# Gathering key pages in pairs along the third and fourth B unit

## The edit

TensorE now raises `s_piece` also in the middle of each of the six pieces of the third and fourth B unit. GpSimd issues the first pair of key pages as before, the next six pairs behind one of these counts each, and the last pair at once after them. The copies of the tails stand at other places among the pairs, and the value pages wait for counts that are higher by six.

```diff
             pe.wait_ge(s_raw, 1)
-            all_tokens(U_B + 2, 3, [lambda i: turn_b(0) if i == 2 * KT + 2 else None])
+            all_tokens(U_B + 2, 3, [lambda i: turn_b(0) if i == 2 * KT + 2 else None], pages=True)
             pe.wait_ge(s_raw, 2)
-            all_tokens(U_B + 3, 0, [lambda i: turn_b(1) if i == 2 * KT else None])
+            all_tokens(U_B + 3, 0, [lambda i: turn_b(1) if i == 2 * KT else None], pages=True)
...
             pool.wait_ge(s_unit, U_B + 2)
-            for n in range(3):
-                key_pages(n)
+            key_pages(0)
             keep_tail(1, 17)
-            for n in range(3, 7):
-                key_pages(n)
+            for n in range(4):
+                pool.wait_ge(s_piece, n + 1)
+                key_pages(1 + n)
             keep_tail(2, 18)
+            for n in range(4, 6):
+                pool.wait_ge(s_piece, n + 1)
+                key_pages(1 + n)
             key_pages(7)
             pool.wait_ge(s_dt, 11)
             pool.dma_start(cum_scr, dtu[:, 0:OWN]).then_inc(s_cumw, 16)
             keep_tail(3, 19)
             pool.wait_ge(s_ktr, 8)
             for n in range(8):
-                pool.wait_ge(s_piece, n + 1)
+                pool.wait_ge(s_piece, 6 + n + 1)
                 load_pages(cache_v, s_vpg, 2 * n, 2 * n + 2)
```

## The computation

```python
def gather_pages(cache, page_table):
    g = cache[page_table]
    return g.reshape(page_table.shape[0], page_table.shape[1] * PAGE_SIZE, SB_KV_HEADS, SB_HEAD_DIM)

attend = functools.partial(sb_decode,
                           k_past=gather_pages(cache_k[layer], page_table),
                           v_past=gather_pages(cache_v[layer], page_table))
```

## The kernel as it stood

| | kernel before |
|---|---|
| median of 3 runs | 686.28 us |
| profiled execution | 685.46 us |
| its span, slowest core (5) | 683.7 us |
| its fastest core (2) | 672.1 us |
| TensorE matmul busy | 662.8 us (97%) |
| VectorE busy | 358.7 us (52%) |
| ScalarE busy | 305.4 us (45%) |
| GpSimd busy | 236.1 us (35%) |
| chain that ended last | TensorE 92%, "issue" 1% |

### Its profile

The page is one execution under the profiler, slowest core; times in us unless marked ns, Lnnn a source line. Parts: engine busy times, 40 slices in busy tenths (PEclk is TensorE's granted clock), DMA queues, the critical chain, the costliest instruction groups (busy, mean ns, idle before and its releaser), DMA issues.

```text
span 683.7 us, 12726 instructions; the slowest of 8 cores (672.1 to 683.7 us)
## 1 busy us (share of the span) xinstructions
PE 662.8 (97%) x5240; PEld 632.4 (92%) x5240; DVE 358.7 (52%) x553; ACT 305.4 (45%) x527; POOL 236.1 (35%) x328
## 2 busy tenths in 40 slices
PE   7996999999999999999999999999999999999994
PEld 5885998999989999999999999999999999999994
DVE  3464863125988887888878887875112042000013
ACT  4371423217686666678766667676110033110001
POOL 0053302423154665565455655553101122220011
PEclk9997999999999999999999999999999999999998
DMA  8662461328122212222222112227999998999820
GB/s 235 211 187 76 111 215 38 117 64 179 62 78 82 64 38 78 82 82 82 72 77 82 36 63 82 82 82 223 329 337 338 294 283 275 297 284 307 268 84 32
DMA packets 36553, 102.65 MB, mean 150 GB/s; under 512 B 4976, under 2 KB 12688, under 8 KB 36496
## 3 DMA queue, kind: packets, MB, share of 16 engines
q1 hardware_dynamic: 27472, 92.37, 42.6%
q10 hardware_dynamic: 6912, 4.20, 3.1%
q0 software_dynamic: 2112, 5.27, 2.7%
HBM read 98.83 MB, written 2.99 MB: 149 GB/s over the span
## 4 chain that ended last, share of the span: by engine, by line
PE 92%; DVE 2%; ACT 2%; DMA 1%; issue 1%; SPq 0%; DVEq 0%
PE PS L730 29%; PE PS L398 14%; PE PS L400 13%; PE PS L399 13%; PE PS L437 7%; PE PS L443 5%; PE PS L650 4%; PE PS L636 2%; PE PS L619 2%; DMA work<-x 1%; PE PS L599 1%; ACT work L800 1%; PE PS L519 1%; PE PS L601 1%; PE PS L424 1%
## 5 line engine op out<-in xcount | busy, mean ns | idle before, releaser
L398 PE MATMUL PS<-xh,wh 128*128 128x342 f32 x576 | 192.0, 333 | 2.2 <-DVE xl L1141 1.8
L400 PE MATMUL PS<-xh,wl 128*128 128x342 f32 x576 | 185.0, 321 | 4.2 <-issue 4.2
L399 PE MATMUL PS<-xl,wh 128*128 128x342 f32 x576 | 184.8, 321 | 0.4 <-issue 0.3
L800 ACT ACTIVATE work<-work 128x1024 f32<-128x1024 f32 (+5 forms) x82 | 77.4, 946 | 128.9 <-DVE work L1361 71.0
L398 PEld LDWEIGHTS PS<-xh,wh 128*128 128x128 f32 x576 | 109.1, 189 | 17.5 <-issue 17.4
L400 PEld LDWEIGHTS PS<-xh,wl 128*128 128x128 f32 x576 | 109.2, 190 | 4.6 <-issue 4.6
L399 PEld LDWEIGHTS PS<-xl,wh 128*128 128x128 f32 x576 | 109.4, 190 | 0.0
L1167 DVE SCALAR_TENSOR_TENSOR xs<-raw,convp_sb,xs 128x1028 f32<-128x1028 f32 x60 | 82.8, 1379 | 2.1
L1520 DVE SCALAR_TENSOR_TENSOR work<-work,PS 128x129 f32<-128x129 f32 x8 | 2.3, 290 | 101.0 <-PE PS L730 101.0
L437 PE MATMUL PS<-xo,ring 128*128 128x129 f32 (+1 forms) x448 | 53.6, 275 | 0.0
L437 PEld LDWEIGHTS PS<-xo,ring 128*128 128x128 f32 x448 | 51.9, 191 | 0.4 <-issue 0.4
(11 more groups left out here) (233 smaller groups left out, 1143.8 us busy)
## 6 DMA issues: line engine op xcount, KB each, us to landing
ring<-w SPq DMA_DIRECT2D x90, 512.0 KB, 5.5
late<-w SPq DMA_DIRECT2D x72, 512.0 KB, 6.1
work<-x SPq DMA_DIRECT2D x4, 513.0 KB, 10.3
big<-x SPq DMA_DIRECT2D x4, 513.0 KB, 13.1
big<-cum_scr ACTq DMA_DIRECT2D x16, 128.0 KB, 3.4
ring<-w SPq DMA_DIRECT2D x4, 256.0 KB, 5.6
kT_v<-h ACTq DMA_DIRECT2D x16, 64.0 KB, 3.2
hl<-hlast POOLq DMA_DIRECT2D x16, 64.0 KB, 5.0
```

What stands on the lines that cost most here:

```text
L398: mm(out, w_hi, hi, start=start, stop=False)
L399: mm(out, w_hi, lo, start=False, stop=False)
L400: return mm(out, w_lo, hi, start=False, stop=stop)
L800: return nc.scalar.activation(out, in_, f, **kw)
```

## Measured

New time over old: 0.9908, so faster.

| | before | after |
|---|---|---|
| median | 686.13 us, 7 runs | 680.06 us, 7 runs (678.85 to 682.89) |
| ratio to the kernel before | | 0.9908, 95% interval 0.9883 to 0.9933 |
| profiled execution | 685.46 us | 678.85 us |
| its span, slowest core | 683.7 us (core 5) | 676.7 us (core 1) |
| TensorE matmul busy | 662.8 us | 660.2 us |

The kernel is 6.1 us faster, at the same number of instructions on TensorE, VectorE and ScalarE. In some executions of any of these kernels one die or both show a lower clock throughout and the time is some per cent longer; all medians here leave them out. The first is each core's span and mean granted clock, and answers to the earlier trace rows: core 5 went from the slowest to the fastest.

What follows compares the result with a forecast made beforehand. TensorE was taken to bound the kernel, held back on slow cores by instruction supply. Of 9.6 us at stake some 8.7 us would be gained: 686.28 - 8.7 gives about 677.5 us, range 674.5 to 683.0.

Steps and rivals of the forecast that it cites:

- That the gathers make the stall: Core 5, 52 to 60 us: key gathers, nearly one every 1.2 us, leave TensorE busy 2.00 + 1.43 us of 8.
- That pairs behind pieces avoid it, as the value pages showed: Key gathers paced one pair per piece of about 4 us, like the value gathers at 113.9 to 141.7 us, cannot pile up.
- That it is TensorE's instruction fetch that is held back: During the key gathers, issued from 40.1 us on, the gathers hold back TensorE's instruction supply; no separate size given.
- That half the clock adds to the loss: Core 5's half-speed stretch behind the stall, 2.4 to 1.2 GHz, counts with the stall in the 9.6 us at stake.
- That of 9.6 us the slowest of eight cores keeps 0.9 us: Core 5 against core 0, 9.6 us; cores differ a little elsewhere, so some 8.7 us are gained.
- That the rescheduled gathers cost almost nothing: Six TensorE increments and a last pair some ten microseconds later, with first key transposes some twenty microseconds behind: small cost.
- a way to lose: Last pairs fall on query weight loads while the stall persists: 2 us lost, 688.5 us; slower by over 0.3% given 0.05.

## Afterwards

### Why the prediction was right, and where a step of it was off

The main cause: key gathers issued by GpSimd behind one another slowed the issue of instructions on the cores of one die. On core 5 TensorE was busy for only 3.43 us of the 8 us from 52 to 60 us, its clock was at half from 53.5 us on, and the span came to 683.7 us against 674.1 us on core 0. Issued in pairs, each behind a count that TensorE raises in the middle of a piece of its work, they left no gap, and the kernel took 680.06 us in place of 686.13 us. With the old order of gathers put back alone it took 686.29 us.

- **That the gathers make the stall: shown.** With the fourteen later key pages packed some 20 us later, the gaps moved there and the time was 685.75 us. With the value pages packed, gaps appeared where none had been, and the kernel took 691.97 us.
- **That pairs behind pieces avoid it, as the value pages showed: shown.** After the change TensorE is busy for 8.00 of 8.00 us from 52 to 60 us on that core, at clock 1.00.
- **That it is TensorE's instruction fetch that is held back: not borne out.** The DMA queue that carries instructions moved no packet from 44 to 64 us on core 5, while TensorE kept issuing slowly. The next came after 64 us, and the last gap had ended at 61.2 us, so none of the gaps ended with its arrival. On core 0 such a packet came amid the gathers, at 56 to 58 us, and nothing stopped. VectorE was late too: it copied transposes at 61.41 us that were done at 52.1 us. Either its own issue was held up, or TensorE's count, for which it waits, reached it late; the trace does not tell these apart. What is slow may thus be something that the engines share. The traces of the cores that stall also lack events: 6035 semaphore updates on core 5 against 6368 on core 0. The paced kernel still has only 6136 on core 5 and no gap, so that loss alone is no stall. Whether the recording of events, which all executions timed here have, plays a part in the stall is open. No run here takes the mechanism apart; what the runs show is that packed gathers bring the stall and pacing removes it.
- **That half the clock adds to the loss: right.** The records show the clock of core 5 at 0.5 for 10.2 us from 53.5 us on, behind the first gaps. TensorE was busy for 6.05 us of these at half speed, which an estimate puts at some 3 us lost. With the 6.5 us of gaps that makes about the 9.6 us by which core 5 lay behind core 0. The Trainium skill, "TensorE: Matmul & The Clock Gate", section "Part 1: The HAM clock gate", has the array run at 1.2 GHz when idle or cold and at 2.4 GHz when busy; the trace agrees, with a granted clock of 1.00 before the gaps and of 0.50 behind the first of them.
- **That of 9.6 us the slowest of eight cores keeps 0.9 us: this term was mis-sized.** On core 5 itself the whole stall was won back, 683.7 to 672.9 us. But the slowest core of the changed kernel spans 677.9 us in the median of its runs, 3.8 us over the 674.1 us that the prediction's sum took as floor, so 3.8 us were kept and 680.06 us came in place of 677.5 us. One core of one execution was taken for the floor. Even the die without gaps has, in the kernel before, its slowest core at 675.3 to 675.7 us in the median of the runs, and with no key gathers at all the slowest core is at 676.5 us and the time at 678.65 us. So some 2.4 of the 3.8 us are the spread of eight cores without any key gathers; the other 1.4 us are within the noise, and the next point is their likely source.
- **That the rescheduled gathers cost almost nothing: nearly.** The landing of the last pair was not the matter. On core 0 it was issued 7.4 us later, at 70.1 us, and the first transpose of keys, at 88.2 us, did not wait for it. But the last pairs share the DMA engines with the loads of the query weights, and the K weights come behind these. The loads' median landing went from 5.3 to 5.8 us on core 0 and from 5.6 to 6.7 us on core 3. TensorE waits 1.1 us in the mean ahead of the first K unit, and 0.3 us with the key gathers left out. With every pair one piece earlier it waited 0.8 us and the kernel took 679.65 us, which is not to be told from 680.06 us. The prediction had named these loads only as a way to lose, tied to a stall that goes on; its 2 us on top of 686.28 us would also have made 688.3 us and not 688.5 us. The Trainium skill, "DMA: Bandwidth & Descriptors", section "Issuing engines are not separate DMA queues", says that transfers started from different engines run on the same 16 DMA engines and interleave; the longer landings agree.

### What to carry to other kernels

When a profile shows an engine idle for "issue" on some cores and not on others that run the same program, look at what GpSimd issues in those microseconds: here long runs of indirect gathers did it, and tying each pair to the progress of the engine they disturb gave back 6.1 us, where the kernel without any key gathers is some 7 us below the one before. Pace by a count that the disturbed engine raises, for it holds the gathers back when that engine falls behind (no other way of pacing was tried here), and end the gathers before the next heavy weight loads begin. Size such a gain against the slowest core of many runs of a kernel without the fault, not against one good core.

### What the runs showed of the hardware

- Fourteen to sixteen gathers of 128 KB, one nearly every 1.2 us, bring gaps in TensorE's issue on the cores of one die of the chip, of 1.7 to 6.5 us in the kernel before, and none on the other die. On one chip cores 5 and 7 suffered most, on the other cores 3 and 1, under the same kernel.
- On the cores hit hardest the gaps set in 9 to 15 us behind the start of a run of gathers, on others of that die up to 21 us. They last some 2 to 5 us beyond the issue of its last one. Runs of two or four made none; two runs of eight made up to 5.5 us of them on a core, in the one execution of that kernel with a trace.
- An engine that is stalled in this way loses twice. With the value pages packed, TensorE of core 5 was busy for 7.77 us of 16 us, and then went on from 124 to 128 us at a mean clock of 0.52 with no gap at all.
